# Projection panels taken two at a time, 512 weight columns a matmul

**Profiler page.** The page is one execution under the profiler, slowest core; times in us unless marked ns, Lnnn a source line. Parts: engine busy times, 40 slices in busy tenths (PEclk is TensorE's granted clock), DMA queues, the critical chain, the costliest instruction groups (busy, mean ns, idle before and its releaser), DMA issues.

```text
span 1828.6 us, 30051 instructions
## 1 busy us (share of the span) xinstructions
PE 1801.3 (99%) x11852; PEld 1607.3 (88%) x11852; DVE 1252.7 (69%) x1662; ACT 516.1 (28%) x849; POOL 502.1 (27%) x568
## 2 busy tenths in 40 slices
PE   7999999999999999999999999999999999999999
PEld 4777777888999988888999999988899999898888
DVE  6656564336358887788697966886657886687665
ACT  3000001003123421322135544432113554442210
POOL 1211211221134014343340002354434000326442
PEclk9999999999999999999999999999999999999999
DMA  9447774321343424355545443545555443345552
GB/s 371 140 158 290 274 256 155 118 92 54 119 147 120 176 81 176 139 187 207 189 174 179 147 139 118 182 165 192 196 184 185 162 161 116 139 162 186 191 199 92
DMA packets 45197, 307.05 MB, mean 168 GB/s; under 512 B 5537, under 2 KB 6049, under 8 KB 8737
## 3 DMA queue, kind: packets, MB, share of 16 engines
q1 hardware_dynamic: 41200, 293.71, 44.3%
q10 hardware_dynamic: 3888, 11.78, 1.8%
HBM read 302.33 MB, written 3.15 MB: 167 GB/s over the span
## 4 chain that ended last, share of the span: by engine, by line
PE 92%; DVE 4%; DMA 1%; issue 1%; ACT 1%; SPq 0%; POOL 0%; DVEq 0%; ACTq 0%; POOLq 0%
PE ps L2247 46%; PE ps L2295 12%; PE ps L2274 9%; PE ps L2335 7%; PE ps L2341 4%; DVE wlo L789 2%; DMA landing<-in_stream 1%; PE ps L2934 1%; PE ps L2317 1%; PE ps L2321 1%; PE ps L2318 1%; PE ps L2958 1%; PE ps L2944 1%; DVE xparts L875 1%; PE ps L2497 1%
## 5 line engine op out<-in xcount | busy, mean ns | idle before, releaser
L789 DVE TENSOR_TENSOR wlo<-landing,whi 128x1024 fp32r<-128x1024 f32 (+1 forms) x482 | 605.4, 1291 | 233.5 <-PE ps L2295 74.9
L2247 PE MATMUL ps<-xparts,whi 128*128 128x256 f32 (+1 forms) x3232 | 496.1, 311 | 3.2 <-ACT xparts L1748 2.1
L2247 PEld LDWEIGHTS ps<-xparts,whi 128*128 128x128 f32 x3232 | 443.8, 191 | 42.3 <-issue 8.1
L702 POOL TENSOR_TENSOR whi<-landing,ones 128x16 fp32r<-128x16 f32 x182 | 83.3, 458 | 1288.4 <-PE ps L2247 714.1
L2247 PE MATMUL ps<-xparts,wlo 128*128 128x256 f32 (+1 forms) x2368 | 347.0, 299 | 1.6 <-DVE wlo L789 1.6
L2247 PEld LDWEIGHTS ps<-xparts,wlo 128*128 128x128 f32 x2368 | 320.1, 191 | 19.9 <-DVE wlo L789 2.6
L705 POOL TENSOR_SCALAR whi<-landing 128x1024 fp32r<-128x1024 f32 x182 | 206.5, 1134 | 0.0
L704 POOL TENSOR_SCALAR whi<-landing 128x1008 fp32r<-128x1008 f32 x182 | 206.3, 1133 | 0.0
L2274 PE MATMUL ps<-xparts,whi 128*128 128x512 f32 x752 | 180.0, 391 | 0.3 <-DVE ws L1630 0.3
L2274 PEld LDWEIGHTS ps<-xparts,whi 128*128 128x128 f32 x752 | 138.3, 188 | 27.5 <-DVE ws L1630 0.5
L2295 PE MATMUL ps<-xparts,whi 128*128 128x256 f32 (+1 forms) x960 | 155.0, 319 | 0.0
(11 more groups left out here) (313 smaller groups left out, 1979.9 us busy)
## 6 DMA issues: line engine op xcount, KB each, us to landing
landing<-in_stream SPq DMA_DIRECT2D x248, 1024.0 KB, 4.8
ws<-in_stream SPq DMA_DIRECT2D x25, 1024.0 KB, 5.0
big<-in_stream SPq DMA_DIRECT2D x4, 1024.0 KB, 5.8
spectra<-big ACTq DMA_DIRECT2D x8, 256.0 KB, 4.4
ws<-spectra ACTq DMA_DIRECT2D x2, 1024.0 KB, 4.8
ws<-in_tabs ACTq DMA_DIRECT2D x1, 1280.0 KB, 6.7
h<-in_xT ACTq DMA_DIRECT2D x1, 1024.0 KB, 5.3
ws<-in_ctxT SPq DMA_DIRECT2D x1, 1024.0 KB, 7.2
```

What stands on the lines that cost most here:

```text
L702: pool.tensor_tensor(hi[:, 0:FIRST], panel[:, 0:FIRST], ones[:, 0:FIRST], ALU.mult)
L789: ins = v.tensor_tensor(part(wlo[:, s % 2]), part(panel), part(whi[:, s % 2]).bitcast(F32), ALU.subtract)
L2247: ins = mm(out, a, b, start=first and opens and k == ks[0], stop=last and k == ks[-1], skip_group_check=True)
```

**Old kernel.**

| | before |
|---|---|
| time, median of 3 runs | 1830.29 us (1829.27 to 1831.8) |
| time of the profiled execution | 1830.41 us |
| its span | 1828.6 us |
| TensorE busy | 1801.3 us (99%) |
| VectorE busy | 1252.7 us (69%) |
| ScalarE busy | 516.1 us (28%) |
| GpSimd busy | 502.1 us (27%) |
| chain of waits, share of TensorE | 92% |
| chain of waits, share of VectorE | 4% |

**Computes.**

```python
def context_states(nc, w_in, lb):            # nc: 256 context tokens x 1024
    p = nc @ w_in[:, :COL_Q]
    v = to_heads(p[..., COL_V:COL_FFW])
    logf_fw, k_fw = hgrn2_forget(p[..., COL_FFW:COL_FBW], lb[0])   # f = lb + (1-lb) * sigmoid(z)
    logf_bw, k_bw = hgrn2_forget(p[..., COL_FBW:COL_Q], lb[1])
    ...
def second_block(x, ...):                    # two layers
    for l in range(DEPTH_2):
        u = rms_norm_2(h, attn_norm[l])      # 256 tokens x 1024
        proj = einsum('bsd,dc->bsc', u, w_in[l])
        (dq, dk, dv, rq, rk, rv, rg, gq, gk, gv, gate_logits) = split_cols(proj, IN_SPLITS)
        ...
```

**Patch.** The third and fourth panel of each layer's projection, and the third with the fourth and the fifth with the sixth panel of the mixer (context only), are taken as pairs. A matmul of a pair moves the same 256 columns of both weight buffers, 512 in all, past one stationary input block. A bank then holds one half of the tokens for both panels, where it held both halves for one panel. The pair waits for both high parts, and in the mixer for ScalarE's evictions of the two panels before it, and it frees buffers by twos. In the first layer two small sums on TensorE move to between the pair's passes, and in the second layer one does.

```diff
@@ ScalarE, mixer @@
-                    last = a.activation(sc[d][:, :, half * COLS:(half + 1) * COLS], ctx_two, ACT.Sigmoid)
+                    for c in range(2):
+                        last = a.activation(sc[d][:, half, c * COLS:(c + 1) * COLS], ps[:, 4 + half, (1 - c) * COLS:(2 - c) * COLS],
+                                            ACT.Sigmoid)
@@ ScalarE, layer @@
-                    two = ps[:, VALUE_BANKS[i]].rearrange("p (u n) -> p u n", n=COLS)
                     dst, k = dests[i]
+                    two = (ps[:, 4 + i] if dst is VD else ps[:, 6:8, k * COLS:(k + 1) * COLS])
+                    if dst is VD:
+                        two = two.rearrange("p (u n) -> p u n", n=COLS)
@@ TensorE @@
+            def panel_pair(g, s, outs, x0, beside=(), after_high=None, after_both=None):
+                def two(w, x, first=False, last=False):
+                    for k in range(KD):
+                        for u, out in enumerate(outs):
+                            ins = mm(out.rearrange("p (n c) -> p n c", c=COLS), x[:, k, x0 + u * P:x0 + (u + 1) * P],
+                                     w[:, 0:2, k * COLS:(k + 1) * COLS], start=first and k == 0, stop=last and k == KD - 1,
+                                     skip_group_check=True)
+                    return ins
+                highs_in(g)
+                highs_in(g + 1)
+                for n, job in enumerate(beside):
+                    one_pass(whi, xhi, s + n, job, first=True)
+                    one_pass(whi, xlo, s + n, job)
+                two(whi, xhi, first=True)
+                if after_high is not None:
+                    after_high()
+                two(whi, xlo).then_inc(hi_used, 2)
+                if after_both is not None:
+                    after_both()
+                lows_in(g + 1)
+                for n, job in enumerate(beside):
+                    one_pass(wlo, xhi, s + n, job, last=True)
+                two(wlo, xhi, last=True).then_inc(panel_used, 2)
@@ TensorE, mixer @@
-                if i >= 6:
-                    last = panel(g, s, feature(opened(halves_of(bank)), 0, T), made=win_made(i))
-                else:
-                    if i >= 2:
-                        pe.wait_ge(win_out, i - 1)
-                    both = token(opened(halves_of(4 + i % 2)), T, COLS)
-                    last = panel(g, s, both, feature(opened(halves_of(bank)), 0, T))
-                last.then_inc(panel_used, 1)
+                panel(g, s, feature(opened(halves_of(bank)), 0, T), made=win_made(i)).then_inc(panel_used, 1)
...
-            for i in range(2, N_FIRST):
+            for i in (2, 4):
+                pe.wait_ge(win_out, i)
+                features = [feature(opened(halves_of((i + n) % 4)), 0, T) for n in range(2)]
+                panel_pair(G_WIN + i, (G_WIN + i) % UNROLL, [ps[:, 4], ps[:, 5]], T, features)
+            for i in range(6, N_FIRST):
                 win(i)
@@ TensorE, layer @@
-                        last = panel(g, s, token(opened(halves_of(j)), 0, COLS),
-                                     within=turn_rstd if l == 0 and i == 3 else None,
-                                     behind=(lambda: boundary_sums(0)) if l == 0 and i == 2 else None)
+                        last = panel(g, s, token(opened(halves_of(j)), 0, COLS))
...
                 for i in range(N_HEADS):
-                    proj(i)
+                    if i == 2:
+                        panel_pair(layer_panel(l, i)[0], (G_LAYER + i) % UNROLL, [ps[:, 6], ps[:, 7]], 0,
+                                   after_high=turn_rstd if l else lambda: boundary_sums(0), after_both=None if l else turn_rstd)
+                    elif i != 3:
+                        proj(i)
                     if l and i == 1:
                         boundary_sums(2 * l)
-                    if l and i == 2:
-                        turn_rstd()
```

**Estimate beforehand.** TensorE was taken to bound both stretches. Mixer, layer 1 and layer 0 losses were added: 1830.3 + 4.3 + 1.6 + 1.7 = 1837.9 us; predicted 1837.8 us, range 1833.5 to 1841.

**Effect.** The edit cost 0.51% of the run time.

With the change the kernel takes 1839.6 us (median of five runs, 1838.4 to 1840.92), against 1830.83 us before in the same comparison: ratio 1.0051, 95% interval 1.004 to 1.0063. It is slower by 8.8 us. The profiled execution has a span of 1837.6 us against 1828.6, so 9.0 us have to be found in it.

A forecast was written before the change was run, and what follows sets the result against it.

The forecast's parts named there:

- The saving is tiny: Per pair, 96 narrow matmuls (11.50 us) become 48 wide ones (10.95 us): 0.55 us saved, 2.2 us for four pairs.
- The mixer waits for evictions: Mixer: first pair waits about 1.4 us for ScalarE to empty banks, second about 4 us; net +4.3 us.
- Layer 1 waits for the second panel's high part: Layer 1: pair waits 2.4 us for GpSimd's high part of the fourth panel; net +1.6 us.
- Layer 0 loses through VectorE's row of work behind the pair: Layer 0: fifth panel's low part starts after the pair, then 4.02 us scaling, then sixth's low part: about +1.7 us.
- The strongest counter-case: Producers get ahead while TensorE stands, later layer waits shrink equally, ScalarE clears banks faster: about 1832 us; chance of same 0.11.

**Why the prediction was right.**

The forecast was 1837.8 us, slower, by new waits that outweigh a small saving; the kernel took 1839.6 us against 1830.83. The main cause is that a pair needs two panels' weights and two emptied PSUM banks at one moment, so TensorE stands until the later one is ready: 1.18 and 3.31 us in the mixer, 1.70 us and later 1.53 us (0.49 before) in layer 0, 2.13 us in layer 1. With the mixer's first pair moved to banks of its own, the ratio to the kernel before fell from 1.0051 to 1.0023; with the layers' pairs undone as well, it fell to 0.9997 (0.9988 to 1.0006). No loss outside the noise is left when the waits are gone. That the total came within 2 us is partly luck: one wait was forecast too long, and other losses were left out.

- **The saving is tiny: right.** The forecast took 0.55 us a pair from 0.120 us a narrow and 0.228 us a wide matmul. Without waits, two pairs shortened the mixer by 1.19 us, 0.6 us each. The two rates fit a fixed 12 ns a matmul plus 0.42 ns a column (0.228 - 0.120 = 0.108 us for 256 columns); a pair only saves 48 of the fixed parts. The Trainium skill, "TensorE: Matmul & The Clock Gate", section "Back-to-back issue gap", gives 2.5 ns plus 512/2.4 ns for the isolated gap, some 0.216 us, and about 0.131 us for a stream of weight loads and matmuls with 512 columns. The 0.228 us measured in this stream is above both.
- **The mixer waits for evictions: right in kind, the sizes off both ways.** Forecast were 1.4 and about 4 us; TensorE stood 1.18 and 3.31 us. The second was too large because ScalarE's rows overlap in the trace: the next one starts before the last has ended (row starts of 486.97 and 487.50 us follow a row that began at 486.48 and lasted 0.60), and the full durations must not be added. Two things were missing. One is the clock: behind the 3.31 us the first 64 matmuls took 9.43 us in the profiled execution, against 7.94 in others. The other is that a wait costs more than the idle time shown: at full clock the mixer's stretch took 73.04 us with the two waits (439.43 to 512.47) and 68.04 without, 5.00 us for 1.18 + 3.31 = 4.49 us of idle time; why is not shown. So the mixer lost 5.3 us in the profiled execution, where 4.3 were forecast, and 3.8 in an execution in which the clock stayed up (73.04 us against 69.23 before the change).
- **Layer 1 waits for the second panel's high part: right, a little small.** The forecast was 1.6 us, from a wait of 2.4 us for GpSimd less the savings; the loss was 2.04: the pair began 2.48 us later than the third panel had (10.50 against 8.02 us behind the stretch's start), its matmuls gave 0.67 back, and the fifth panel's low part, which also starts only at the pair's end, cost 0.23. With the first of the three passes taken panel by panel, so that the second high part is needed later, the loss fell to 0.20 us.
- **Layer 0 loses through VectorE's row of work behind the pair: right, a little small.** The forecast was 1.7 us, because VectorE can make the fifth panel's low part only after the pair, then scales for 4 us, and only then makes the sixth panel's low part; the loss was 2.12. The forecast left out that this pair, too, waits for its second high part, 1.70 us. The pair began 1.87 us late, gave back 0.78 by its end and lost 1.03 in the panels behind it. Putting the 4.8 us of scaling behind the sixth panel's low part left 0.31 us. Taking the first pass panel by panel left 1.74, since two small sums on TensorE between the passes then wait 1.16 us for VectorE's additions instead.
- **The strongest counter-case, that later waits shrink by as much, did not come.** All three stretches kept their loss to the end; the rest of the program gave back 0.5 us.

Little of the measured 8.8 us is lower clock. At the same mean granted clock, 0.998, three executions of the changed kernel spanned 1837.3 us on average and seven of the kernel before 1829.1: 8.3 us apart. At 1.000, the kernel with TensorE kept busy in the mixer's second wait spanned 1835.4 us, and twelve executions of the kernel before 1827.2 on average: 8.2 us apart. The clock is given to three places, and the kernel before spanned 1.9 us more at 0.998 than at 1.000, so I estimate that about 1 us stays open. Whether the change makes the clock fall more often is also open: none of its five executions was above 0.998, where 25 of 33 of the kernel before were, but five are few, and keeping TensorE busy in the wait brought no gain in the time (ratio 1.0052).

**What to carry to other kernels.**

Doubling the moving width saves only the fixed part of each matmul: take both rates from rows of the same program before regrouping, here 12 ns each, 0.6 us in 11.5. Merging two steps that were double-buffered ends the overlap between them: list what the merged step needs at once (both weight buffers, both banks, the evictions behind them) and read from the timeline when the last of these is ready. If pairs are still wanted, give them banks that nobody is emptying: here that left a gain of 0.6 us a pair, too small for the time to show. Letting the first pass need one panel only helped in one layer (a loss of 0.20 in place of 2.04 us) and hardly in the other (1.74 in place of 2.12), where another wait took its place.

**What the hardware showed unexpectedly.**

The granted clock can fall behind a wait of 2 to 3 us, and does so in some executions only. After 3.31 us of idleness ahead of the mixer's second pair, one profile shows 0.60 over the next 4.25 us, while two others, after the same wait, show 1.00 and 7.94 us for the same 64 matmuls. During the wait itself the one profile still shows 1.00; 0.50 appears when the matmuls are running again, from 491 to 493 us. After 2.1 us in layer 1, one profile shows 0.69 and 5.48 us for 16 wide matmuls, and that of the changed kernel 3.89. The Trainium skill, "TensorE: Matmul & The Clock Gate", section "Part 1: The HAM clock gate", says that an idle array falls to half rate and that the point at which busy matmuls get back to full rate varies from run to run. The fall to 0.50 behind the idle 3.31 us agrees with the first; that the fall itself comes in some executions only is what the traces here show. A new wait of this length therefore costs its own length, some 0.26 us around it (5.00 us for the mixer's two waits with 4.49 us of idle time) and, some of the time, about 1.5 us more behind it.
